# Values computed two head pairs ahead, three attention-branch tiles moved into pairs 2 to 4, and a weight ring of 6, 31 and 38 slots

## The edit

The value tile of a pair is computed two pairs ahead instead of one, into one of two buffers (`vbuf_even`, `vbuf_odd`). The memory comes from `csum`, the running sums of the decays: they are now written into `zn`, and the exponential of the sums into `kap`. So key tile 1 moves from the softmax stage to the second query stage, value tile 1 from pair 0 to the softmax stage, and each later value tile one pair ahead, the last of them from pair 6 to pair 5. Three of the four attention-branch tiles (12 slots) move from pair 7 to pairs 2, 3 and 4, and one more RWKV-branch tile moves from the end of the scan into pair 7. The ring grows a second time, from 31 to 38 buffers, at the slot that lies 31 behind the first bb slot, and new buffers are taken at once, ahead of the old ones. The queue's wait ahead of the buffers that lie on the preparation is kept, and has one semaphore more (`tok_done`).

```diff
@@ -59,7 +60,8 @@
 SLOT = 1024
 WS_K = SLOT // P
 WM_K = SLOT // WIDE
-RAW_RING, RAW_RING_LATE, PART_RING = 6, 31, 2
+RINGS, PART_RING = (6, 31, 38), 2
+RAW_RING, RAW_RING_LATE = RINGS[0], RINGS[1]
 SPLIT_LEAD = 3
 SQ_RING = 4
 SQ_BY_DVE = [k % 5 == 4 for k in range(KD)]
@@ -69,7 +71,7 @@
 PAIR_GATES = [0, 1, 1, 1, 1, 1, 2, 0]
 
 
-BA_PAIR, EARLY_PAIRS = 7, 6
+BA_PAIRS, EARLY_PAIRS = (2, 3, 4, 7), 6
 
 C_MUK, C_MUR, C_MUV, C_DB, C_IB, C_KK, C_KA, C_RK, C_LW, C_LB = range(10)
 NCST = 10
@@ -122,21 +124,21 @@
         "att_a": [_ws("vatt", 0, KEYS)],
         "att_b": [_ws("katt", 1, KEYS), _ws("vatt", 1, KEYS)],
         "query_a": [_wm("q", 0), _rwkv_tiles(0)[1]],
-        "query_b": [_wm("q", 1), _rwkv_tiles(0)[2]],
-        "softmax": _rwkv_tiles(1)[:1],
+        "query_b": [_wm("q", 1), _rwkv_tiles(1)[0], _rwkv_tiles(0)[2]],
+        "softmax": _rwkv_tiles(1)[1:2],
         "probs": [_wm("gate", 0)],
         "values": _rwkv_tiles(1)[2:],
     }
     gates = iter([_wm("gate", j) for j in range(1, 2 * NG)])
     for p in range(PAIRS):
-        phases[p] = [_rwkv_tiles(p + 1)[1]] if p + 1 < PAIRS else []
-        phases[p] += [next(gates) for _ in range(PAIR_GATES[p])]
-        if p + 2 < PAIRS:
-            phases[p] += _rwkv_tiles(p + 2)[::2]
-    phases[BA_PAIR] += [_wm("ba", j, PAIRS) for j in range(NG)]
+        keys, values, r = [[t] for t in _rwkv_tiles(p + 2)] if p + 2 < PAIRS else [[], [], []]
+        phases[p] = values + [next(gates) for _ in range(PAIR_GATES[p])] + keys
+        if p in BA_PAIRS:
+            phases[p].append(_wm("ba", BA_PAIRS.index(p), PAIRS))
+        phases[p] += r
     early = [_wm("bp", j, EARLY_PAIRS) for j in range(NG)]
-    phases[PAIRS - 1] += early[:1]
-    phases["end"] = early[1:]
+    phases[PAIRS - 1] += early[:2]
+    phases["end"] = early[2:]
     late = [_wm("bb", j, PAIRS - EARLY_PAIRS) for j in range(NG)] + [_wm("out", j) for j in range(NG)]
     for j in range(NF):
         late += [_wm("fg", j), _wm("fu", j)]
@@ -151,7 +153,8 @@
 TILES = [t for tiles in PHASES.values() for t in tiles]
 TILE_AT = {(t.name, t.index): m for m, t in enumerate(TILES)}
 
-WOVEN = {("v", "gate", "k", "r"): "vggvgggkgggkrr", ("q", "v"): "qqqqvqqqqv", ("q", "r"): "qqqrqqqrqq"}
+WOVEN = {("v", "gate", "k", "r"): "vggvgggkgggkrr", ("v", "gate", "k", "ba", "r"): "vggvgggkgggkbbbbrr",
+         ("q", "k", "r"): "qqqqkqqqqkrr", ("q", "v"): "qqqqvqqqqv", ("q", "r"): "qqqrqqqrqq"}
 
 
 def _stream(tiles):
@@ -173,6 +176,7 @@
 N_SLOTS = len(SLOTS)
 LATE_SLOT = FIRST_SLOT[TILE_AT["gate", 6]]
 BB_SLOT = FIRST_SLOT[TILE_AT["bb", 0]]
+GROWTH = [LATE_SLOT + RINGS[0], BB_SLOT + RINGS[1]]
 OUT_SLOT = FIRST_SLOT[TILE_AT["out", 0]]
 SUMMED = [m for m, t in enumerate(TILES) if t.wide and t.name != "fd"]
 SUM_AT = {m: s for s, m in enumerate(SUMMED)}
@@ -266,12 +270,17 @@
 
 
 
-def _ring(short, long, start):
+def _ring():
 
 
     buffer, use, before, last = [], [], [], {}
+    waiting = collections.deque(range(RINGS[0]))
     for n in range(N_SLOTS):
-        b = n % short if n < start else (n - start + start % short) % long
+        if n in GROWTH:
+            stage = GROWTH.index(n)
+            waiting.extendleft(reversed(range(RINGS[stage], RINGS[stage + 1])))
+        b = waiting.popleft()
+        waiting.append(b)
         buffer.append(b)
         before.append(last.get(b))
         use.append(0 if b not in last else use[last[b]] + 1)
@@ -279,7 +288,7 @@
     return buffer, use, before
 
 
-RAW_AT, RAW_USE, RAW_BEFORE = _ring(RAW_RING, RAW_RING_LATE, LATE_SLOT)
+RAW_AT, RAW_USE, RAW_BEFORE = _ring()
 SPLIT_SLOTS = [n for n, (m, _) in enumerate(SLOTS) if TILES[m].name in SPLIT_TILES]
 SPLIT_AT = {n: i for i, n in enumerate(SPLIT_SLOTS)}
 
@@ -333,13 +342,14 @@
 
     y_att, cp = keep("y_att", [PAIRS, OWN]), keep("cp", [PAIRS, NCST])
     rstd_col = keep("rstd_col", [2])
-    masks, vbuf = keep("masks", [N_MASK], u8), keep("vbuf", [T_SEQ])
+    masks, vbuf_odd = keep("masks", [N_MASK], u8), keep("vbuf_odd", [T_SEQ])
     H_own = keep("H_own", [KD, SHIFTED])
     front = Arena(nc, keep.at)
     whi = [front(f"whi{s}", [SLOT], f32r) for s in range(PART_RING)]
     wlo = [front(f"wlo{s}", [SLOT], f32r) for s in range(PART_RING)]
     H = front("H", [KD, 2, T_SEQ], f32r)
     H_end = front.at
+    vbuf = [front("vbuf_even", [T_SEQ]), vbuf_odd]
     rstd = front("rstd", [T_SEQ])
     rstd_two = front("rstd_two", [2, OWN])
     low = front("low", [T_SEQ])
@@ -352,11 +362,11 @@
     scan_end = front.at
 
     rw = Arena(nc, scan_end)
-    grow, csum, icl, kmod = (rw(n, [T_SEQ]) for n in ("grow", "csum", "icl", "kmod"))
+    grow, icl, kmod = (rw(n, [T_SEQ]) for n in ("grow", "icl", "kmod"))
     free_end = rw.at
     kap, bvec = rw("kap", [T_SEQ]), rw("bvec", [T_SEQ])
     zn_qown = [rw(f"zn_qown{s}", [T_SEQ + OWN]) for s in range(3)]
-    ksq = kap
+    ksq = inv_decay = kap
     zn, qown = [b[:, 0:T_SEQ] for b in zn_qown], [b[:, T_SEQ:T_SEQ + OWN] for b in zn_qown]
     a_own, bonus_in = rw("a_own", [OWN]), rw("bonus_in", [OWN])
     bonus, gbuf = ([rw(f"{n}{s}", [OWN]) for s in range(3)] for n in ("bonus", "gbuf"))
@@ -402,6 +412,7 @@
     raw += [late(f"raw{s}", [SLOT]) for s in range(RAW_RING, RAW_RING_LATE)]
     merge_tmp = late("merge_tmp", [TPG, OWN])
     assert late.at <= free_end
+    raw += [late(f"raw{s}", [SLOT]) for s in range(RAW_RING_LATE, RINGS[-1])]
     after = Arena(nc, late.at)
 
     last = Arena(nc, after.at)
@@ -428,7 +439,7 @@
         down_acc = banks[4:8]
 
 
-        raw_loaded = [sem(f"raw_loaded{s}") for s in range(RAW_RING_LATE)]
+        raw_loaded = [sem(f"raw_loaded{s}") for s in range(RINGS[-1])]
         hi_ready, lo_pool, lo_dve, slot_done = sem("hi_ready"), sem("lo_pool"), sem("lo_dve"), sem("slot_done")
 
         bank_read, shaped = sem("bank_read"), sem("shaped")
@@ -587,6 +598,7 @@
                     sp.wait_ge(slot_done, LATE_SLOT)
                 if RAW_AT[n] == raw_over_prep and RAW_USE[n] == 0:
 
+                    sp.wait_ge(tok_done, 3 * (PAIRS - 1))
                     sp.wait_ge(shaped, len(SHAPED))
                     sp.wait_ge(bonus_read, PAIRS)
                     sp.wait_ge(prep_ready, PAIRS)
@@ -686,9 +698,11 @@
 
             def prep_exps(p):
                 act.wait_ge(cum_ready, p + 1)
-                A.activation(grow[:], csum[:], ACT.Exp, scale=LAMBDA)
-                A.activation(zn[p % 3], zn[p % 3], ACT.Exp, scale=-LAMBDA)
+                csum = zn[p % 3]
+                A.activation(inv_decay[:], csum, ACT.Exp, scale=LAMBDA)
                 A.activation(a_own[:], csum[:, own], ACT.Exp, scale=-LAMBDA)
+                A.drain()
+                A.activation(zn[p % 3], grow[:], ACT.Exp, scale=-LAMBDA)
                 A.activation(carry[p % 3][:, 0:NB - 1], carry[p % 3][:, 0:NB - 1], ACT.Exp, scale=-LAMBDA
                              ).then_inc(exps_ready, 1)
 
@@ -877,7 +891,7 @@
                     "low": lambda: (lowmu[:, 0:1], low[:]),
                     "dg": lambda: (lowmu[:, 1 + t.index:2 + t.index], low_gate[t.index][:]),
                     "k": lambda: (cp[:, t.index, C_MUK:C_MUK + 1], kbuf[t.index % 2][:]),
-                    "v": lambda: (cp[:, t.index, C_MUV:C_MUV + 1], vbuf[:]),
+                    "v": lambda: (cp[:, t.index, C_MUV:C_MUV + 1], vbuf[t.index % 2][:]),
                     "r": lambda: (cp[:, t.index, C_MUR:C_MUR + 1], rbuf[t.index % 2][:]),
                 }[t.name]()
                 if t.width == T_SEQ:
@@ -888,8 +902,8 @@
                                     ).then_inc(bank_read, 1)
                     cur, prev = proj[:, 3:3 + OWN], proj[:, 2:2 + OWN]
                 fence()
-                if t.name == "v" and t.index:
-                    dve.wait_ge(tok_done, 3 * t.index)
+                if t.name == "v" and t.index >= 2:
+                    dve.wait_ge(tok_done, 3 * (t.index - 1))
                 V.tensor_tensor(dst, prev, cur, SUB)
                 fence()
                 V.scalar_tensor_tensor(dst, dst, mu, cur, MUL, ADD).then_inc(shaped, 1)
@@ -957,20 +971,21 @@
 
             def prep_sums(p):
 
+                csum = zn[p % 3]
                 dve.wait_ge(decay_read, p + 1)
+                if p >= 3:
+                    dve.wait_ge(y_done, p - 2)
                 for t in range(NB):
                     V.tensor_tensor_scan(blk(csum, t), ones, blk(grow, t), 0.0, MUL, ADD)
                 fence()
-                V.tensor_copy(middle[:].unsqueeze(2), by_block(csum[:])[:, :, HALF - 1:HALF])
-                fence()
-                V.tensor_tensor(by_block(csum[:]), by_block(csum[:]),
+                V.tensor_copy(middle[:].unsqueeze(2), by_block(csum)[:, :, HALF - 1:HALF])
+                fence()
+                V.tensor_tensor(by_block(csum), by_block(csum),
                                 middle[:].unsqueeze(2).to_broadcast([P, NB, P]), SUB)
                 fence()
```

(23 more changed lines are left out.)

## What the kernel has to compute

```python
D_MODEL, SEQ, WINDOW, BLOCK = 2048, 512, 128, 128
ATTN_HEADS, ATTN_KV_HEADS, HEAD_DIM = 16, 4, 64
RWKV_HEADS, RWKV_HEAD_SIZE, RWKV_WIDTH = 16, 64, 1024
FFN_HIDDEN = 5632

def rwkv7_time_mix(r, k, v, dw, da, dg, ...):
    w_log = -softplus(-(decay_bias + tanh(dw) @ decay_up)) - 0.5
    decay = exp(-exp(w_log))
    a = sigmoid(iclr_bias + da @ iclr_up)
    g = sigmoid(dg) @ gate_up
    kk = k * k_k, normalised per head
    k_mod = k * (1.0 + (a - 1.0) * k_a)
    def step(S, inp):                       # over the 512 tokens
        sa = einsum('bhij,bhj->bhi', S, -kk_t)
        S = S * w_t + sa * (kk_t * a_t) + v_t * k_t
        return S, einsum('bhij,bhj->bhi', S, r_t)
    ...
    y = group_norm(y) * lnx_w + lnx_b + (sum(r * k_mod * r_k)) * v
    return y * g

def reference(x, ...):
    h = rms_norm(x, norm_mix)
    p = h @ w_in
    q, k_att, v_att, rw, gate_a, gate_b = split_last(p, IN_SPLITS)
    r, k, v, dw, da, dg = split_last(token_shift_mix(rw, tshift_mix), ...)
    y_attn = sliding_window_attention(q, k_att, v_att, attn_sinks)
    y_rwkv = rwkv7_time_mix(r, k, v, dw, da, dg, ...)
    merged = (sigmoid(gate_a) * (y_attn @ w_branch_attn)
              + sigmoid(gate_b) * (y_rwkv @ w_branch_rwkv))
    x = x + merged @ w_out
    h = rms_norm(x, norm_ffn)
    x = x + (silu(h @ ffn_gate) * (h @ ffn_up)) @ ffn_down
    return rms_norm(x, norm_final)
```

## Baseline

| what | value |
|---|---|
| time, median of 3 runs | 1089.55 us (1089.41 to 1145.33) |
| the profiled execution's own time | 1079.17 us |
| its span on the slowest core | 1076.5 us (all cores: 1067.7 to 1076.5) |
| TensorE busy | 894.2 us, 83% of the span |
| VectorE busy | 427.6 us, 40% |
| ScalarE busy | 250.6 us, 23% |
| HBM read | 253.63 MB |
| TensorE waiting for a weight slot, lines L1271 and L1264, ahead of their matmuls | 78.1 and 41.3 us |

### One profiled run, no edit

The page is one execution under the profiler, slowest core; times in us unless marked ns, Lnnn a source line. Parts: engine busy times, 40 slices in busy tenths (PEclk is TensorE's granted clock), DMA queues, the critical chain, the costliest instruction groups (busy, mean ns, idle before and its releaser), DMA issues.

```text
span 1076.5 us, 17801 instructions; the slowest of 8 cores (1067.7 to 1076.5 us)
## 1 busy us (share of the span) xinstructions
PE 894.2 (83%) x7566; PEld 468.7 (44%) x7566; DVE 427.6 (40%) x772; ACT 250.6 (23%) x473; POOL 98.9 (9%) x50
## 2 busy tenths in 40 slices
PE   3899798999999999999998897667766776766775
PEld 1585556867676766667555432111111111111112
DVE  7840268876777777686854411000000000000003
ACT  6312233243433334343432301000000000000010
POOL 6301111011111111111000000000000000000000
PEclk9899899999999999998998999999999999999998
DMA  9377662154443435352699999999999999999993
GB/s 284 104 211 247 220 193 89 61 145 138 126 132 113 137 118 165 118 165 79 190 331 334 330 333 329 336 319 349 325 338 327 326 342 326 342 331 328 341 329 133
DMA packets 72382, 255.31 MB, mean 237 GB/s; under 512 B 8304, under 2 KB 9584, under 8 KB 72304
## 3 DMA queue, kind: packets, MB, share of 16 engines
q1 hardware_dynamic: 72304, 254.19, 73.1%
HBM read 253.63 MB, written 0.52 MB: 236 GB/s over the span
## 4 chain that ended last, share of the span: by engine, by line
PE 45%; DMA 39%; DVE 11%; DVEq 2%; issue 1%; ACT 1%; POOL 0%; SPq 0%
DMA raw<-w_slots 39%; PE bank L1271 10%; PE bank L1286 6%; PE bank L1288 5%; PE bank L1287 5%; PE bank L1281 3%; DVE kbuf L893 1%; DVE H L1026 1%; DVE middle L964 1%; PE bank L1306 1%; PE bank L1592 1%; PE bank L1455 1%; PE bank L1620 1%; DVEq L857 1%; PE bank L1468 1%
## 5 line engine op out<-in xcount | busy, mean ns | idle before, releaser
L1271 PE MATMUL bank<-raw,H 128*64 128x512 f32 x704 | 189.0, 616 | 80.7 <-DMA raw<-w_slots 78.1
L1286 PE MATMUL bank<-H,whi 128*128 128x512 f32 x272 | 121.6, 447 | 25.2 <-DVE H L1026 12.3
L1271 PEld LDWEIGHTS bank<-raw,H 128*64 128x64 f32 x704 | 35.8, 135 | 223.3 <-DMA raw<-w_slots 187.4
L1264 PE MATMUL bank<-raw,G 128*64 128x512 f32 x352 | 94.8, 616 | 41.8 <-DMA raw<-w_slots 41.3
L617 POOL TENSOR_TENSOR wlo<-raw,whi 128x1024 fp32r<-128x1024 f32 x32 | 77.7, 2430 | 387.0 <-ACT whi L624 387.0
L1287 PE MATMUL bank<-H,whi 128*128 128x512 f32 x272 | 110.5, 406 | 0.0
L1288 PE MATMUL bank<-H,wlo 128*128 128x512 f32 x272 | 110.2, 405 | 0.0
L624 ACT ACTIVATE token_major<-bank 128x512 f32<-128x512 f32 x38 | 22.7, 597 | 371.0 <-PE bank L1271 370.9
L938 DVE TENSOR_TENSOR gate_n<-bank,rstd 128x256 f32<-128x256 f32 x11 | 4.7, 424 | 231.2 <-PE bank L1306 231.1
L1286 PEld LDWEIGHTS bank<-H,whi 128*128 128x128 f32 x272 | 53.1, 195 | 53.4 <-issue 20.2
L1271 PE MATMUL bank<-raw,H_own 128*64 128x512 f32 x320 | 75.7, 598 | 0.7 <-DMA raw<-w_slots 0.6
(11 more groups left out here) (244 smaller groups left out, 1159.2 us busy)
## 6 DMA issues: line engine op xcount, KB each, us to landing
raw<-w_slots SPq DMA_DIRECT2D x470, 512.0 KB, 18.6
X<-xT SPq DMA_DIRECT2D x8, 512.0 KB, 11.3
ups<-w_ups SPq DMA_DIRECT2D x8, 192.0 KB, 7.5
cst<-consts SPq DMA_DIRECT2D x1, 512.0 KB, 12.6
resid<-x_own SPq DMA_DIRECT2D x1, 512.0 KB, 19.8
out<-final SPq DMA_DIRECT2D x2, 256.0 KB, 2.2
mask_stage<-mask_f SPq DMA_DIRECT2D x1, 224.0 KB, 5.2
att_const<-att_cst SPq DMA_DIRECT2D x1, 104.0 KB, 6.0
```

The lines of the kernel that those rows point to most:

```text
L1264: return PE.matmul(down_acc[c][heads[e], :], G2[t.index % 2][:, k, :], columns, start=t.index == 0 and k < 2, stop=t.index == NF - 1 and k ...
L1271: return PE.matmul(dense[BANK[s.tile]][heads[k_at % 2], :], tokens, columns, start=k_at < 2, stop=k_at >= t.slots * WM_K - 2)
L1286: PE.matmul(bank[:], hi, H[:, s.k, 0, :], start=s.tile_start, stop=False)
```

## Timing with the edit

Run time went down by 1.1%.

The changed kernel takes 1076.6 us (median of 4 runs, 1074.6 to 1080.34), the kernel before 1089.48 us: a ratio of 0.9889, 95% interval [0.9855, 0.9923], 12 us faster by the ratio and 12.9 us by the medians. The profiled execution after has a span of 1074.4 us on its slowest core (1064.7 to 1074.4), against 1076.5 before. That is 2 us and not 12, mostly because the weight stream ran faster in the first profile of before; the first experiment settles that.

What follows compares the result with a forecast made beforehand. TensorE bounds until about 521 us, then the weight stream. Growth about 3 us later less 18.9 us of stream gives -16 us; 9 to 11 us of pause leave about -5 us: 1085 us, range 1072 to 1095 us.

Steps and rivals of the forecast that it cites:

- The end is the time at which the ring grows, plus the stream of the slots left, plus any pause: From about 521 us to the end: the stream bounds, at 1.58 us for every 512 KB slot left after the growth.
- 12 slots are worth 18.9 us and cost TensorE 12.3 us: 12 ba slots moved ahead of the growth: 18.9 us less stream behind it; TensorE pays 10.3 us plus about 2 us.
- The growth comes 3 us later: Ring growth, now at the start of pair 6: about +3 us, putting the end at -16 us without a pause.
- the price of a value tile: Value tile 7 leaving pair 6: counted as 20 us, with about 5 us of the pair's own matmuls behind the growth.
- The wait for the stream in the second query stage, ahead of pair 0, is worth 4 us when a key tile fills it: Second query stage: key tile 1 fills part of a 9.06 us wait for the stream, counted as 4 us.
- The stream pauses 9 to 11 us for the end of pair 6: Behind the growth: 20 free buffers last some 35 us, pair 6 an estimated 44 us, so 9 to 11 us are lost.
- The last y comes out nearly level, and 38 buffers hide little more: Later wait for the last y: nearly level with the stream, the ring of 38 hiding little more; no size given.
- Net -5 us: Whole kernel: about 5 us faster, 1085 us; chance 0.92 of a time within 2% of before.
- a stream without a pause: Case in which the stream never pauses after the growth: the end moves by -16 us, to 1073 us.

Runs made afterwards that it cites:

- the first experiment: The kernel before run again with no edit, for a profile from the same chip and hour as the other runs: stream at 328 GB/s, median 1088.0 us.

## Afterwards

### Why the size was off, and where the gain came from

The main cause is the move of the three ba tiles. Their 12 slots of 512 KB no longer stand in the stretch that the weight stream bounds, and they are paid for in a stretch that TensorE bounds, where the stream had time. Moved alone in the kernel before (with one bp tile, which moves along), they made it 9.2 us faster (ratio 0.9915 [0.9901, 0.9928]), out of the 12 us of the whole change. With the ba tiles put back into pair 7 and all else changed, the bp tile too, the ratio was 0.9974 [0.9906, 1.0043]. Each ratio is to the kernel before that ran beside it.

Some terms first. The ring grows when TensorE is through with the slots ahead of gate tile 6; from there on the stream, which had to wait, starts anew. A pair starts with its first transposes. The last y is the output of pair 7, for which the slots from the 63rd behind the first of gate tile 6 on wait. Comparisons of profiles are with a second profile of before, in which the stream runs at the 328 GB/s of the changed kernel (the first had 333), and figures are medians over the cores. Point by point, as the prediction put it:

1. *The end is the time at which the ring grows, plus the stream of the slots left, plus any pause.* Right, and the account closes to 1 us. The stream starts anew at 522.5 us before and 511.6 us after: 10.9 us earlier. From there it has 178.3 MB left before and 173.0 MB after, 10 slots less or 16.1 us (12 moved, but two more were already loaded before). By the DMA share it stands idle 3.8 us before and 17.2 us after: 13.4 us more. The sum is -13.6 us; the stream's end came 12.7 us earlier.
2. *12 slots are worth 18.9 us and cost TensorE 12.3 us.* Right. From the start of pair 7 to the end the changed kernel takes 20.7 us less, and pairs 2, 3 and 4 grew by 4.2, 3.5 and 3.5 us, 11.2 in sum.
3. *The growth comes 3 us later.* Wrong by 14 us: it came 11 us earlier (8 us against the first profile). The step that failed is the price of a value tile. The prediction split the 25 us or so that pair 6 spends ahead of the growth into 20 us for the value tile and 5 us for the pair's own work. I had multiplied 48 matmuls by some 0.42 us, the mean duration of one. But the trace's matmuls overlap: from start to start they take 0.231 us, so a tile takes 11.1 us at full clock, and 12.3 to 14.1 us in pair 6 of before, where a part ran at the lower clock. Pair 6 had 27 us ahead of the growth, so 13 to 15 us of them were the pair's own and not 5, and all of that now comes behind the growth. The same price stood for the tile that is now computed ahead of pair 0. So pair 6 began 15.7 us later, where the prediction's terms give 28, and had 27 us less ahead of the growth, where they have 25. The Trainium skill, "TensorE: Matmul & The Clock Gate", section "Back-to-back issue gap", gives the gap of an isolated matmul at full clock as the columns over 2.4 GHz plus 2.5 ns, and about 131 ns per matmul of 512 columns for a sustained stream of weight loads and matmuls. With the first (216 ns by that formula) the trace agrees for the tiles of the core's own tokens (6.87 us for 32 records, 215 ns each), and is 7% above it for the value and key tiles (231 ns); the 131 ns are not reached by either.
4. *The wait for the stream in the second query stage, ahead of pair 0, is worth 4 us when a key tile fills it.* Right by the first profile of before, low by the second: pair 0 starts 6.9 or 4.1 us later with a tile of 11.1 us more ahead of it, so 4 or 7 us were filled. A part of that may be the clock: from 115 to 130 us the granted clock was 0.66 to 0.89 by core before and 1.00 on every core of the changed kernel. With the tile taken out of that stage again the time was 3 us longer (1079.9 us, ratio 0.9919 [0.9838, 0.9999]), within the intervals, and not 13 us, as the price of 20 us would have it.
5. *The stream pauses 9 to 11 us for the end of pair 6.* Nearly: the gap between its packets is 8 to 15 us by core, 12.2 in the median. Pair 6 was said to take 44 us and took 47.9. What was missing is TensorE's clock. In the last 15 us of the pair the granted clock was 0.57 to 0.77 on seven of the eight cores and 1.00 on the eighth, where before, with the value tile in the pair, it was 1.00 on every core. The length of the pair goes with it: the core with a granted clock of 1.00 in pair 6 took 45.0 us, those at 0.91 to 0.93 47.8 to 48.0 us, those at 0.87 or 0.88 49.3 to 50.1 us.
6. *The last y comes out nearly level, and 38 buffers hide little more.* Right: the stream waits 1.1 us for it. With the ring held at 31 the ratio was 0.9904 against 0.9889, within the intervals. With the pause at the end of pair 6 taken away, by letting the ring go round in 26 buffers until pair 6 was over, the kernel took 1077.5 us beside 1076.6: the stream stood later instead, between 600 and 620 us, for want of buffers that pair 7 had not yet freed.
7. *Net -5 us.* Too small, by the third step: by the prediction pair 6 ended at 524 + 44 = 568 us, in the trace at 560. That 1076.6 us lies in the range of 1072 to 1095 us is in part luck: it is near the 1073 us that were given for a stream without a pause, and the pause came.

That the prediction's 14 us of error in the growth turned into only 8 us of error in the time is itself a finding. Behind an earlier growth stand two limits: only 20 new buffers are free until pair 6 ends, and later the buffers come free only as pair 7 works through its tiles. With the ba tiles back in pair 7 the stream started anew 21 us earlier than before, and the time was that of before within its interval. So the lead of the values, taken alone, is worth 1 to 3 us here by the ratios, which their intervals don't tell from nothing; it takes 8 to 11 us out of pair 6 and puts 4 to 7 us ahead of pair 0.

A third thing takes gain away, and the time of the slowest core hides it. Beside the tile moves alone on the same chip, the lead of the values (with the ring held at 31) made the median core of an execution 4.9 us faster and the slowest 1.9 us. In the profile of that run pair 6, now with little filler, takes 44.7 to 44.8 us on the four cores whose granted clock is 1.00 in it and 49.5 to 49.7 us on the three at 0.87 or 0.88, and these three end last. Why the clock falls on some cores only, with TensorE as busy before it, stays open, and no run here kept it up on all of them.

### What to carry to other kernels

The time of a tile on TensorE is read from the distance between the starts of its matmuls, not from their mean duration, which counts the overlap twice. When a transfer is moved out of a stretch bound by the stream into one bound by compute, the gain is its stream time less its compute time, and it can be counted from two rows. Starting a stream earlier gains only as many transfers as there are free buffers until the next event that frees some; count those before the start is moved, and if a pause is taken away, look for the next wait that stands right behind it. When filler is taken out of a stretch, read the granted clock of that stretch on every core, and not only the time of the slowest.
